# A mixture-of-experts layer on one core: the first half product of the next item issued ahead of the present item's down product

## The chip, the cores and the metric

The kernel runs on 1 core of one Trainium2 chip. The metric is the device time of one execution in microseconds (us). A kernel's time is the median of several executions.

## The reference, cut to what matters

One layer over 1024 tokens of width 1024, all in float32. A mixer (adaptive norm, a gated linear recurrence, a spatial gating unit, an output projection) is followed by a mixture of 32 experts, of which each token takes 4. The change touches only the experts:

```python
logits = (hf @ router_w).astype(jnp.float32) + router_b.astype(jnp.float32)
top_logit, top_e = lax.top_k(logits, TOP_K)          # 4 of 32
gates = jax.nn.softmax(top_logit, axis=-1)
...
def expert_block(args):
    xb, e = args
    gu = xb @ w_gu[e] + b_gu[e]                      # 1024 -> 2 x 1024
    g, lin = jnp.split(gu, 2, axis=-1)
    g = jnp.minimum(g, SWIGLU_LIMIT)
    lin = jnp.clip(lin, -SWIGLU_LIMIT, SWIGLU_LIMIT)
    act = g * jax.nn.sigmoid(SWIGLU_ALPHA * g) * (lin + 1.0)
    return act @ w_down[e] + b_down[e]               # 1024 -> 1024
```

The results are weighted by the gates and added up by token.

## The kernel before

The engines run one program each and meet at semaphores. Up to some 470 us the mixer and the router run; then come the experts, and after them a last norm.

**Items and units.** The tokens of an expert are sorted on the chip into units of 32 tokens, and up to four units make an item. With these inputs there are 47 items with 143 units for 32 experts. The items of one expert follow each other, and a register loop runs over the items (on TensorE `Fori(0, last_item)`, L1342 and on). Item `g` has its own number of units, read from a table.

**Weights.** An expert has 12 chunks of 1 MB: chunks 0 to 7 of the gate/linear weights (each an eighth of the 1024 inputs) and chunks 8 to 11 of the down weights. Each chunk has one place in on-chip memory, so the next expert's chunk can come only when the present expert is done with that place. SyncE issues all chunks in order (`load_chunk`, L458), and before each group of four it waits for one counter: `freed[0]` for chunks 0 to 3, `freed[1]` for 4 to 7, `freed[2]` for 8 to 11. Each counter goes up once per item, on TensorE, and SyncE waits for the value that belongs to the last item of an expert. Biases follow chunk 3.

**TensorE's order.** For one item (`gate_and_linear_of`, L1290) it multiplies the first half of the inputs (chunks 0 to 3) for all units, one after the other, then the second half (chunks 4 to 7) for all units. Unit `u` accumulates in bank `u`. The first unit waits for each chunk (`w_arrived`); the others find it there. The first matmul of the second half raises `freed[0]`. Then `down_of` (L1323) issues eight small matmuls of a token list (`make_list`, L1142, its first one raises `freed[1]`), the down product of each unit (`down`, L1206, which waits for `at_made`, the turned activation of that unit, from the third unit on for a drained bank, and in the first unit for chunks 8 to 11), and four small matmuls (`repeat_rows`, L1155, which raises `freed[2]`). So the loop body is: down product of item `g`, then both halves of item `g + 1`.

**The other engines.** VectorE, per item: it turns the gathered rows of the next item (`block_rows`), makes the one-hot matrix for a later token list (`make_onehot`), activates each unit (`activate`, L1820: drains the bank, which raises `lin_biased`, applies limits and the gate, turns the result), takes the repeated rows and makes indices and gates for later items (`rows_here`, `make_idx`, `make_gates`), reads a list (`read_list`), and drains each down result (`result`, L1841). ScalarE makes the sigmoid and the modulated rows `izT` of the next item (`modulate`; its first half waits for `freed[0]` and raises `z_made[0]`, its second half for `freed[1]`). GpSimd gathers the rows of a later item and adds each unit's result into the accumulator in memory by an indirect transfer. The transfers of SyncE and GpSimd have a queue each and share 16 DMA engines.

Of the kernel before, what the change touches and what calls it, by code (L numbers as in the profile page):

```python
# [17 lines left out]
ALU = mybir.AluOpType  # L18
# [24 lines left out]
SEMW = 16  # L43
# [108 lines left out]
def build(nc, ins, out):  # L152
# [9 lines left out]
    with ExitStack() as ctx:  # L162
# [178 lines left out]
        w_arrived = [sem(f"w_arrived{q}") for q in range(CHUNKS)]  # L341
# [10 lines left out]
        freed = [sem(f"freed{c}") for c in range(3)]  # L352
# [32 lines left out]
        def by_units(eng, units, u, body):  # L385

            with eng.If_lt(units, u + 1):
                eng.nop()
            with eng.Else():
                body()  # L390
                eng.nop()
# [516 lines left out]
        def _(pe):  # L908
# [233 lines left out]
            def make_list(n, release=None):  # L1142

                pe.wait_ge(hot_made, n)
                if not (isinstance(n, int) and n == 1):
                    pe.wait_ge(list_read, n - 1)
                for t in range(TT):
                    values = first6[:, t, :] if isinstance(n, int) and n == 1 else cur6[:, t, :]
                    last = pe.matmul(psum[:, 6, 0:6], onehot[:, t, :], values,  # L1149
                                     start=(t == 0), stop=(t == TT - 1), skip_group_check=True)  # L1150
                    if t == 0 and release is not None:
                        last.then_inc(release, 1)
                last.then_inc(list_made, 1)

            def repeat_rows(n, release=None):  # L1155

                pe.wait_ge(list_read, n)
                if not (isinstance(n, int) and n == 1):
                    pe.wait_ge(rows_taken, n - 1)
                for u in range(UMAX):  # L1160
                    ins_ = pe.matmul(psum[:, 7, 6 * u:6 * u + 6], repeat[:, u, :, :].rearrange("p i n -> p (i n)"),
                                     lst_b, start=(u == 0), stop=True, skip_group_check=True)
                    if u == 0 and release is not None:
                        ins_.then_inc(release, 1)
                ins_.then_inc(rows_repeated, 1)
# [3 lines left out]
            before_ = pe.alloc_register("before_")  # L1169
            expert = pe.alloc_register("expert")  # L1170
            arrived = pe.alloc_register("arrived")
            level = pe.alloc_register("level")

            def load_word(turn, i):
# [2 lines left out]
            def begin_item():  # L1177
                pe.reg_alu(expert, loaded[0], 0, ALU.max)
                pe.reg_alu(units, loaded[1], 1, ALU.max)
                pe.reg_alu(before_, loaded[2], 0, ALU.max)  # L1180
                pe.reg_mul(arrived, expert, SEMW)
                pe.reg_add(arrived, arrived, SEMW)

            def wait_unit(sem_, n):

                pe.reg_add(level, before_, n)
                pe.wait_ge(sem_, level)

            def gate_and_linear(u, half, release=None, first=False, between=None):

                for k in range(4 * half, 4 * half + 4):
                    if u == 0:
                        pe.wait_ge(w_arrived[k], SEMW if first else arrived)
                    rhs = gu_slab(k).rearrange("p (a n) -> p a n", a=2)
                    for j in range(4):
                        last = pe.matmul(psum[32 * j:32 * j + 32, u, :].rearrange("p (a n) -> p a n", a=2),  # L1196
                                         izT[:, k, u * UNIT:(u + 1) * UNIT], rhs[:, :, 256 * j:256 * j + 256],
                                         start=(k == 0), stop=(k == KT - 1), skip_group_check=True)
                        if release is not None and k == 4 * half and j == 0:
                            last.then_inc(release, 1)  # L1200
                    if between is not None:
                        between(k % 4)
                if half == 1:
                    last.then_inc(gu_made, 1)
# [77 lines left out]
            by_units(pe, units, 1, first_1b)  # L1282
            make_list(4)
            by_units(pe, units, 2, first_2b)
            repeat_rows(4)
            by_units(pe, units, 3, first_3b)
            total = item_count(pe)
            last_item = pe.snap(total - 1)

            def gate_and_linear_of(g):  # L1290

                pe.wait_ge(z_made[0], g + 1)
                gate_and_linear(0, 0)

                def first_3():
                    gate_and_linear(3, 0)

                def first_2():
                    gate_and_linear(2, 0)
                    by_units(pe, units, 3, first_3)  # L1300

                def first_1():
                    gate_and_linear(1, 0)
                    by_units(pe, units, 2, first_2)

                by_units(pe, units, 1, first_1)
                pe.wait_ge(z_made[1], g + 1)
                gate_and_linear(0, 1, release=freed[0], between=lambda k: load_word(g + 1, k) if k < 3 else None)

                def second_3():  # L1310
                    gate_and_linear(3, 1)

                def second_2():
                    gate_and_linear(2, 1)
                    by_units(pe, units, 3, second_3)

                def second_1():
                    gate_and_linear(1, 1)
                    by_units(pe, units, 2, second_2)

                by_units(pe, units, 1, second_1)

            def down_of(g):  # L1323

                make_list(g + 5, release=freed[1])
                down(0)

                def down_3():
                    down(3)

                def down_2():
                    down(2)
                    by_units(pe, units, 3, down_3)

                def down_1():
                    down(1)
                    by_units(pe, units, 2, down_2)

                by_units(pe, units, 1, down_1)
                repeat_rows(g + 5, release=freed[2])  # L1340

            with pe.Fori(0, last_item) as g:  # L1342
                down_of(g)
                begin_item()
                gate_and_linear_of(g + 1)
            down_of(last_item)


        @block.vector
        def _(dve):  # L1350
# [314 lines left out]
            def read_list(n):  # L1665

                dve.wait_ge(list_made, n)
                dve.tensor_copy(lst_b, psum[:, 6, 0:6]).then_inc(list_read, 1)
# [135 lines left out]
            with dve.Fori(0, total) as g:  # L1804
# [10 lines left out]
                e = item_value(dve, IT_E, g, 0, NE - 1)  # L1815
                bias_at = dve.snap((e % 2) * BIAS)
                block_rows(g + 1)
                make_onehot(g + 3)

                def activate(u):  # L1820

# [43 lines left out]
                rows_here(g + 4, step)  # L1865
                make_idx(g + 2, step)
                make_gates(g + 2, step)
                read_list(g + 5)
                step(dve.tensor_copy(gate_cur, gate_of[:, bass.ds(g * UMAX, UMAX)]))
                dve.wait_ge(acc_out, prior * SEMW + SEMW * TT)  # L1870
                result(0)
# [10 lines left out]
                    by_units(dve, units, 2, result_2)  # L1882

                by_units(dve, units, 1, result_1)
                assert count_[0] == STEPS

            dve.wait_ge(fing_in, SEMW)
# [30 lines left out]
```

## Time and profile before

| what | us |
|---|---|
| median of 3 runs | 2158.96 (2157.0 to 2162.47) |
| the profiled execution | 2157.87 |
| its span, first to last instruction | 2156.2 |
| TensorE matmul busy in it | 1965.7 (91%) |
| VectorE, ScalarE, GpSimd busy | 1000.4, 355.8, 506.2 |
| DMA moved | 527.11 MB, mean 244 GB/s |

The profile is of one execution. Its span is 1.7 us shorter than that execution's time. In the timeline one gate/linear product is a run of matmuls at line L1196 (64 records for a unit), one down product a run at L1216 (64 records for a unit); L1149 and L1161 are the small matmuls around them. "[x <-DMA name]" behind a row is the idle time of the engine before it and what ended it.

### The profile page before, as it was taken

How to read it: one execution, taken by the hardware profiler on the slowest of the kernel's cores; microseconds unless marked ns; L12 is line 12 of the kernel's file. 1: busy time of each engine (PE TensorE's matmuls, PEld its weight loads, DVE VectorE, ACT ScalarE, POOL GpSimd, SP SyncE). 2: the span in 40 equal slices, each digit the busy share in tenths (PEclk: the TensorE clock that was granted, in tenths of full speed). 3: DMA queues.
4: the chain of work that ended last, by engine and by line, in shares of the span. 5: the costliest groups of instructions: out<-in, count | busy, mean ns of one | idle time of the engine just before them, and what ended most of it. 6: DMA issues, size and time to landing. Idle time of an engine off the chain costs nothing.

```text
span 2156.2 us, 51729 instructions
## 1 busy us (share of the span) xinstructions
PE 1965.7 (91%) x20251; PEld 803.9 (37%) x20252; DVE 1000.4 (46%) x2259; ACT 355.8 (17%) x729; POOL 506.2 (23%) x536
## 2 busy tenths in 40 slices
PE   3998999978999999999998879879999998999994
PEld 2443444433334434434433223324334333333341
DVE  6437756345435544445444334344344444443544
ACT  3025311221011111011111101111011111111113
POOL 3000022022313222312323121322213232332231
PEclk9998999988999999999998889999999999999997
DMA  9332226322737739475799999799999779973355
GB/s 329 125 117 79 71 85 195 137 109 105 235 88 241 268 83 336 143 262 182 238 393 387 404 385 401 253 393 400 390 393 382 270 271 397 384 275 94 108 189 183
DMA packets 128947, 527.11 MB, mean 244 GB/s; under 512 B 17185, under 2 KB 47921, under 8 KB 79761
## 3 DMA queue, kind: packets, MB, share of 16 engines
q1 hardware_dynamic: 95344, 470.39, 56.4%
q0 software_dynamic: 33568, 56.29, 11.3%
q8 instruction: 19, 0.31, 0.1%
q14 instruction: 16, 0.12, 0.0%
HBM read 494.22 MB, written 32.38 MB: 244 GB/s over the span
## 4 chain that ended last, share of the span: by engine, by line
PE 73%; DMA 16%; DVE 5%; SPq 3%; ACT 2%; issue 1%; POOL 1%; DVEq 0%; POOLq 0%; ACTq 0%
PE psum L1196 39%; PE psum L1216 19%; DMA big<-in_exp_w_gu_dram 10%; PE psum L1105 5%; PE psum L949 5%; DMA big<-in_exp_w_down_dram 4%; PE psum L1042 2%; SPq L458 2%; DMA big<-in_w_in_dram 1%; PE psum L989 1%; DVE big L1447 1%; PE psum L1149 0%; SPq L439 0%; DVE r L1892 0%; DVE gacc L1385 0%
## 5 line engine op out<-in xcount | busy, mean ns | idle before, releaser
L1196 PE MATMUL psum<-big,r 128*32 128x512 f32 x9152 | 1029.0, 607 | 62.0 <-DMA big<-in_exp_w_gu_dram 54.3
L1196 PEld LDWEIGHTS psum<-big,r 128*32 128x32 f32 x9152 | 292.0, 112 | 751.3 <-issue 651.8
L1216 PE MATMUL psum<-big,r 128*32 128x256 f32 x9152 | 511.7, 382 | 25.2 <-DMA big<-in_exp_w_down_dram 13.2
L1216 PEld LDWEIGHTS psum<-big,r 128*32 128x32 f32 x9152 | 292.2, 110 | 222.9 <-DMA big<-in_exp_w_down_dram 20.9
L849 ACT ACTIVATE r<-r,shift 128x128 f32<-128x128 f32 x376 | 154.2, 480 | 1008.4 <-PE psum L1196 953.5
L645 POOL COPY gather_idx<-r 128x4 int32 (+1 forms) x48 | 9.0, 188 | 1040.1 <-DVE r L1682 1040.1
L1824 DVE TENSOR_TENSOR r<-psum,r 128x256 f32<-128x256 f32 x143 | 60.6, 424 | 410.2 <-PE psum L1196 409.6
L656 POOL DMA_INDIRECT acc_rows<-r,scatter_idx x143 | 228.7, 1599 | 77.8 <-POOL scatter_idx L687 39.0
L648 POOL DMA_INDIRECT r<-hs_rows,gather_idx x192 | 191.9, 999 | 85.3 <-issue 44.8
L1784 DVE STREAM_TRANSPOSE r<-r 128x1024 f32<-128x1024 f32 x47 | 97.8, 2080 | 169.6 <-DMA r<-hs_rows,gather_idx 112.2
L949 PE MATMUL psum<-r,big 128*128 128x512 f32 x384 | 167.8, 597 | 2.9 <-DMA big<-in_w_in_dram 2.9
L1844 DVE TENSOR_TENSOR r<-psum,r 128x256 f32<-128x256 f32 x143 | 60.7, 425 | 219.8 <-PE psum L1216 206.6
L856 ACT ACTIVATE r<-r 128x256 f32<-128x256 f32 x143 | 59.6, 417 | 404.9 <-DVE r L1830 404.9
L1105 PE MATMUL psum<-big,r 128*128 128x512 f32 x256 | 112.2, 594 | 0.8 <-DMA big<-in_w_out_dram 0.6
L949 PEld LDWEIGHTS psum<-r,big 128*128 128x128 f32 x384 | 73.2, 192 | 94.3 <-issue 91.2
L1839 DVE STREAM_TRANSPOSE r<-r 128x256 f32<-128x256 f32 x143 | 93.5, 654 | 4.9
L1835 DVE TENSOR_TENSOR r<-r 128x256 f32<-128x256 f32 x143 | 60.9, 426 | 50.4 <-ACT r L856 50.4
L1847 DVE SCALAR_TENSOR_TENSOR r<-r,g1row,g_rows 128x256 f32<-128x256 f32 x143 | 69.4, 485 | 5.1
L1105 PEld LDWEIGHTS psum<-big,r 128*128 128x128 f32 x256 | 47.8, 190 | 59.2 <-issue 57.8
L1385 DVE SCALAR_TENSOR_TENSOR gacc<-big,cact,gacc 128x512 f32<-128x512 f32 x84 | 63.1, 752 | 3.0
L1837 DVE TENSOR_TENSOR r<-r 128x256 f32<-128x256 f32 x143 | 60.8, 425 | 4.9
L598 POOL TENSOR_TENSOR r<-r,big 128x512 f32<-128x512 f32 x8 | 12.0, 1497 | 217.0 <-DVE r L1539 217.0
(265 smaller groups left out, 973.3 us busy)
## 6 DMA issues: line engine op xcount, KB each, us to landing
big<-in_exp_w_gu_dram SPq DMA_DIRECT2D x256, 1024.0 KB, 10.8
big<-in_exp_w_down_dram SPq DMA_DIRECT2D x128, 1024.0 KB, 14.1
big<-in_ada_w_dram SPq DMA_DIRECT2D x12, 2048.0 KB, 12.9
r<-in_x_dram SPq DMA_DIRECT2D x16, 512.0 KB, 12.6
big<-in_w_in_dram SPq DMA_DIRECT2D x4, 2048.0 KB, 20.1
r<-in_exp_b_gu_dram SPq DMA_DIRECT2D x128, 64.0 KB
big<-in_w_out_dram SPq DMA_DIRECT2D x2, 2048.0 KB, 13.3
hs_rows<-r POOLq DMA_DIRECT2D x8, 512.0 KB, 2.9
```

The lines of the kernel that those rows point to most:

```text
L648: pool.indirect_dma_start(z_quarters[:, u, :], None, hs_quarters, bass.IndirectOffsetOnAxis(ap=gather_idx[:, u:u + 1], axis=0)).then_inc(r ...
L656: pool.indirect_dma_start(acc_quarters, bass.IndirectOffsetOnAxis(ap=scatter_idx[:, u:u + 1], axis=0), y_sb[:, u, :], None, bounds_check=4 ...
L849: ins_ = act.activation(izT[:, k, :].rearrange("p (u n) -> p u n", u=UMAX), z_blocks[:, :, k, :], ACT.Identity, bias=shift2[:, 1, k:k + 1] ...
L949: last = pe.matmul(b, w[:, k, m * P:(m + 1) * P], zT[:, k, th * 512:(th + 1) * 512], start=(k == 0), stop=(k == KT - 1))
L1105: last = pe.matmul(b, src[:, ct % CT, t * P:(t + 1) * P], ring(("wout", dh))[:, ct, :], start=(ct == 0), stop=(ct == 2 * CT - 1))
L1196: last = pe.matmul(psum[32 * j:32 * j + 32, u, :].rearrange("p (a n) -> p a n", a=2), izT[:, k, u * UNIT:(u + 1) * UNIT], rhs[:, :, 256 * ...
L1216: ins_ = pe.matmul(psum[32 * i:32 * i + 32, 4 + u % 2, 0:256], actT[:, u, f, :], down_slab(f)[:, 256 * i:256 * i + 256], start=(f == 0), s ...
L1385: ins_ = dve.scalar_tensor_tensor(out=a, in0=w[:, k, :], scalar=cact[:, k:k + 1], in1=a, op0=ALU.mult, op1=ALU.add)
L1784: dve.transpose(z_blocks, z_quarters.rearrange("p u (n k) -> p u k n", k=KT)).then_inc(z_blocked, 1)
L1835: dve.tensor_tensor(gsig_sb[:, u % 2, :], gate_u, sig_sb[:, u % 2, :], ALU.mult).then_inc(gsig_made, 1)
L1839: dve.transpose(actT[:, u, :, :], act_sb[:, u % 2, :].rearrange("p (n k) -> p k n", k=KT)).then_inc(at_made, 1)
L1847: dve.scalar_tensor_tensor(out=y_sb[:, u, :], in0=y_sb[:, u, :], scalar=gate_cur[:, u:u + 1], in1=g2_rows[:, :], op0=ALU.mult, op1=ALU.mul ...
```

## The change

On TensorE the first unit's first half product of item `g + 1` is taken out of `gate_and_linear_of` and put into a new function, `begin_next`, which runs ahead of the down product of item `g`. It has its own register for the chunks' arrival (`arrived_next`), since the next item can belong to the next expert, and it waits for `z_made[0]`, for the drained bank 0 (`lin_biased`), and chunk by chunk for chunks 0 to 3. `repeat_rows` now stands at the head of the loop body, for a list one item earlier, and raises `freed[1]`; `make_list` stands behind the down product and raises `freed[2]`. On VectorE `make_onehot` goes behind `make_gates`, and `read_list` behind the down results. The last item has nothing moved ahead of its down product.

```diff
--- before.py
+++ after.py
@@ -1169,6 +1169,7 @@
             before_ = pe.alloc_register("before_")
             expert = pe.alloc_register("expert")
             arrived = pe.alloc_register("arrived")
+            arrived_next = pe.alloc_register("arrived_next")
             level = pe.alloc_register("level")
 
             def load_word(turn, i):
@@ -1181,6 +1182,11 @@
                 pe.reg_mul(arrived, expert, SEMW)
                 pe.reg_add(arrived, arrived, SEMW)
 
+            def next_expert():
+                pe.reg_alu(expert, loaded[0], 0, ALU.max)
+                pe.reg_mul(arrived_next, expert, SEMW)
+                pe.reg_add(arrived_next, arrived_next, SEMW)
+
             def wait_unit(sem_, n):
 
                 pe.reg_add(level, before_, n)
@@ -1190,7 +1196,7 @@
 
                 for k in range(4 * half, 4 * half + 4):
                     if u == 0:
-                        pe.wait_ge(w_arrived[k], SEMW if first else arrived)
+                        pe.wait_ge(w_arrived[k], SEMW if first else arrived if half else arrived_next)
                     rhs = gu_slab(k).rearrange("p (a n) -> p a n", a=2)
                     for j in range(4):
                         last = pe.matmul(psum[32 * j:32 * j + 32, u, :].rearrange("p (a n) -> p a n", a=2),
@@ -1282,15 +1288,18 @@
             by_units(pe, units, 1, first_1b)
             make_list(4)
             by_units(pe, units, 2, first_2b)
-            repeat_rows(4)
             by_units(pe, units, 3, first_3b)
             total = item_count(pe)
             last_item = pe.snap(total - 1)
 
+            def begin_next(g):
+
+                next_expert()
+                pe.wait_ge(z_made[0], g + 1)
+                wait_unit(lin_biased, 1)
+                gate_and_linear(0, 0)
+
             def gate_and_linear_of(g):
-
-                pe.wait_ge(z_made[0], g + 1)
-                gate_and_linear(0, 0)
 
                 def first_3():
                     gate_and_linear(3, 0)
@@ -1322,7 +1331,6 @@
 
             def down_of(g):
 
-                make_list(g + 5, release=freed[1])
                 down(0)
 
                 def down_3():
@@ -1337,13 +1345,17 @@
                     by_units(pe, units, 2, down_2)
 
                 by_units(pe, units, 1, down_1)
-                repeat_rows(g + 5, release=freed[2])
 
             with pe.Fori(0, last_item) as g:
+                repeat_rows(g + 4, release=freed[1])
+                begin_next(g + 1)
                 down_of(g)
+                make_list(g + 5, release=freed[2])
                 begin_item()
                 gate_and_linear_of(g + 1)
+            repeat_rows(last_item + 4, release=freed[1])
             down_of(last_item)
+            make_list(last_item + 5, release=freed[2])
 
 
         @block.vector
@@ -1815,7 +1827,6 @@
                 e = item_value(dve, IT_E, g, 0, NE - 1)
                 bias_at = dve.snap((e % 2) * BIAS)
                 block_rows(g + 1)
-                make_onehot(g + 3)
 
                 def activate(u):
 
@@ -1865,7 +1876,7 @@
                 rows_here(g + 4, step)
                 make_idx(g + 2, step)
                 make_gates(g + 2, step)
-                read_list(g + 5)
+                make_onehot(g + 3)
                 step(dve.tensor_copy(gate_cur, gate_of[:, bass.ds(g * UMAX, UMAX)]))
                 dve.wait_ge(acc_out, prior * SEMW + SEMW * TT)
                 result(0)
@@ -1882,6 +1893,7 @@
                     by_units(dve, units, 2, result_2)
 
                 by_units(dve, units, 1, result_1)
+                read_list(g + 5)
                 assert count_[0] == STEPS
 
             dve.wait_ge(fing_in, SEMW)
```

## Rows read from the trace of the kernel before

**Rows 1.** The page: slices of DMA, queue of GpSimd's transfers, chain by line.

```profile
DMA  9332226322737739475799999799999779973355
...
q0 software_dynamic: 33568, 56.29, 11.3%
...
PE psum L1196 39%; PE psum L1216 19%; DMA big<-in_exp_w_gu_dram 10%; PE psum L1105 5%; PE psum L949 5%; DMA big<-in_exp_w_down_dram 4%; PE psum L1042 2%; SPq L458 2%; DMA big<-in_w_in_dram 1%; PE psum L989 1%; DVE big L1447 1%; PE psum L1149 0%; SPq L439 0%; DVE r L1892 0%; DVE gacc L1385 0%
```

**Rows 2.** Waits of TensorE in the expert products: us in total, times, longest.

```profile
PE psum L1196 <- DMA big<-in_exp_w_gu_dram: 54.3, 35, 3.7
...
PE psum L1216 <- DMA big<-in_exp_w_down_dram: 13.2, 13, 1.8
...
PE psum L1216 <- DVE r L1839: 7.6, 3, 3.1
...
PE psum L1216 <- DVE r L1844: 4.3, 1, 4.3
```

**Rows 3.** Table by stretches: us, busy (instructions) by engine, clock, DMA share, GB/s.

```profile
1059.00:1381.00 322.00, 277.05 (x3144) 99.79 (x3136) 127.85 (x324) 42.28 (x105) 76.10 (x77) 0.92 1.02 387
1397.00:1684.00 287.00, 266.83 (x3252) 103.36 (x3248) 127.57 (x326) 39.51 (x98) 74.22 (x74) 0.98 1.02 387
1754.00:1898.00 144.00, 135.58 (x1666) 52.69 (x1656) 67.09 (x174) 21.77 (x54) 37.75 (x38) 0.99 1.02 386
1381.00:1397.00 16.00, 16.00 (x192) 6.12 (x196) 5.74 (x12) 0.00 (x0) 7.50 (x8) 1.00 0.26 49
```

**Rows 4.** Timeline of TensorE, 1441 to 1488: start, us, operation, count, idle before.

```profile
1441.33 1.94 PE L1196 MATMUL psum<-big,r 128*32 128x512 f32 x8 [1.43 <-DMA big<-in_exp_w_gu_dram]
...
1447.51 25.10 PE L1196 MATMUL psum<-big,r 128*32 128x512 f32 x232 [1.68 <-DMA big<-in_exp_w_gu_dram]
...
1472.82 14.02 PE L1216 MATMUL psum<-big,r 128*32 128x256 f32 x256
```

**Rows 5.** Timeline of TensorE: products of other items.

```profile
1069.11 10.57 PE L1216 MATMUL psum<-big,r 128*32 128x256 f32 x192
...
1111.51 27.67 PE L1196 MATMUL psum<-big,r 128*32 128x512 f32 x256
...
1517.46 26.70 PE L1196 MATMUL psum<-big,r 128*32 128x512 f32 x232 [3.53 <-DMA big<-in_exp_w_gu_dram]
```

**Rows 6.** L458, down chunks issued from 1153.6, 1487.0, 1558.5, 1632.3, 1877.9: issue to landing.

```profile
DMA to landing us min/median/max: 6.0/10.2/13.9
...
DMA to landing us min/median/max: 8.9/13.1/16.5
...
DMA to landing us min/median/max: 8.3/12.5/16.0
...
DMA to landing us min/median/max: 6.6/10.8/14.5
...
DMA to landing us min/median/max: 12.2/16.1/19.0
```

**Rows 7.** L458, chunk 1 of experts 9, 22, 28, issued at 1091.6, 1570.3, 1814.8.

```profile
DMA to landing us min/median/max: 10.4/10.4/10.4
...
DMA to landing us min/median/max: 10.5/10.5/10.5
...
DMA to landing us min/median/max: 16.8/16.8/16.8
```

**Rows 8.** L458, four down chunks issued at 953.0 to 954.3 on an empty queue.

```profile
DMA to landing us min/median/max: 4.8/9.2/13.3
```

**Rows 9.** Table by stretches around 1804, where TensorE waits and goes on.

```profile
1800.00:1804.00 4.00, 0.84 (x12) 0.10 (x8) 0.00 (x0) 0.00 (x0) 3.01 (x2) 1.00 1.10 322
1804.20:1807.40 3.20, 3.20 (x20) 0.85 (x16) 3.18 (x3) 0.00 (x0) 0.00 (x0) 0.50 1.00 339
```

**Rows 10.** VectorE: the one-hot matrix by lines; end of a first down result.

```profile
L1776 DVE TENSOR_TENSOR r<-r 128x1024 bf16 x50 | 61.1, 1222 | 0.3
...
1412.11 0.49 DVE L1847 SCALAR_TENSOR_TENSOR r<-r,g1row,g_rows 128x256 f32<-128x256 f32 x1
```

## The prediction, as it went on record before the change was timed

> **What bounds the kernel now.** I read the page's slices first, then the chain, the waits of TensorE, the table by stretches, and last the timeline of single items with the landings of the weight transfers.
>
> The slices show the DMA engines at 7 to 9 tenths from slice 20 to slice 35, with gaps of a slice [rows 1]. The chain puts 58% of the span on the two expert products (L1196 and L1216) and 14% on the weight transfers [rows 1]. So two resources share the bound, and the table by stretches says where. In three stretches, 1059 to 1381, 1397 to 1684 and 1754 to 1898 us, the 16 DMA engines are full (share 1.02, 386 to 387 GB/s), 753 us in all; between them DMA falls to 0.26 and TensorE is busy for all of it (16.00 of 16.00 us) [rows 3]. In the three full stretches DMA is the bound: whatever makes its queue run empty there makes the kernel longer by that much.
>
> The waits of TensorE are small: 54.3 us for gate/linear weights, 13.2 us for down weights, and for the activation of the first unit, which the change covers, 7.6 us in three places, the longest 3.1; one more wait of 4.3 us is for a down bank, in the first item [rows 2]. The reader is to see that the direct aim of the change is worth 11.9 us at most.
>
> **The sizes.** A four-unit item shows them. Its chunk 3 (the last of the first half of the weights) arrives at 1447.51, the down product starts at 1472.82 and takes 14.02 us, 3.50 a unit; 256 matmuls, so 64 a unit [rows 4]. A gate/linear product of four units that waits for nothing takes 27.67 us [rows 5]: the half product of one unit is an eighth of it, 3.46 us, and one chunk of that 0.87.
>
> **The change, part by part.**
>
> *The moved half product.* Nothing is added: the 32 records of 3.46 us go from behind the down product to ahead of it, in 46 items. In place of a saving there are three new waits ahead of the down product: the next item's modulated rows (z_made), the drained bank 0 (lin_biased), and chunks 0 to 3 of the next item's expert. Behind them, in TensorE's order, stands the whole down product; behind that the release of the down weights (freed[2], for which SyncE's queue of transfers waits), VectorE's results and GpSimd's scatters.
>
> Within one expert (15 of the 46 places) the chunks are there already: no wait. At a border between experts they are not. Chunks 0 to 3 of the next expert are released when the second half of the present product begins, so on an empty queue the first lands some 4.8 us after that and the others about 3 apart [rows 8], nearly 14 us for all, while TensorE has 3.5 us per unit left. For four units that suffices; for three it is about even, and short where the queue is full; for one or two it is short by far. Now TensorE has the down product for that time; afterwards it stands in front of it.
>
> Whether this costs time is decided by the DMA queue. Follow it from chunk 3 of expert e to chunk 8 of e+1 (its first down chunk, released by the down product of e). With the change, all of this lies in series on TensorE: the last chunk 0.87; the down product of the item before, 3.5 a unit (n units); the rest of the first half, 3 × 3.46 = 10.4; the second half, 13.9; the list matmuls, 0.3; the moved half product, 3.46; the down product, 14.0; then 5.1 from release to landing on an empty queue (4.8 and 0.3 of issuing) [rows 4, 8]. The sum is 48.0 + 3.5 n for an expert of one four-unit item. There are five of these in the full stretches; their down products start at 1139, 1473, 1544, 1618 and 1864, of the form of the one shown [rows 4].
>
> Before the change the same way took, with the down chunks issued at 1153.6, 1487.0, 1558.5, 1632.3 and 1877.9 and the first landing 6.0, 8.9, 8.3, 6.6 and 12.2 us later [rows 6]:
> - experts 9 to 10, n = 3: chunk 1 landed at 1091.6 + 10.4 = 1102.0, chunk 3 some 6.2 us after chunk 1 (1441.33 to 1447.51 in the item shown) [rows 4, 7], so 1108.2 to 1159.6, 51.4. After: 58.5. Loss 7.1.
> - 18 to 19, n = 1: 1447.5 to 1495.9, 48.4 [rows 4, 6]. After: 51.5. Loss 3.1.
> - 20 to 21, n = 2: 1517.5 to 1566.8, 49.3 [rows 5, 6]. After: 55.0. Loss 5.7.
> - 22 to 23, n = 3: 1570.3 + 10.5 + 6.2 = 1587.0 to 1638.9, 51.9 [rows 6, 7]. After: 58.5. Loss 6.6.
> - 28 to 29, n = 3: 1814.8 + 16.8 + 6.2 = 1837.8 to 1890.1, 52.3 [rows 6, 7]. After: 58.5. Loss 6.2.
>
> Together 28.7 us, lost because the DMA queue runs empty just before chunk 8 of these five experts; within a full stretch nothing gives it back. At borders behind three units the way from chunk 3 to chunk 8 is 0.9 + 10.5 + 5.1 = 16.5 us against some 16.3 now: nothing. Behind one or two units it is 2.7 us or more shorter than the queue needs: nothing.
>
> *The ends.* In the first item the half product fills the wait for activation and most of the 4.3 us for the bank [rows 2]; 3 us gained, of which I keep 2, because the first full stretch starts earlier by that. At the restart after the pause at 1381 TensorE comes later behind the queue's last chunk than now, because the two-unit down product (7.0 us) may then stand in the way of the first half that releases the next chunks: between 0 and 7.0, I take +2. Behind the last full stretch TensorE alone sets the end: the first down product there stands behind a moved half (3.5 later), the last one does not (3.5 back): 0. The waits for activation of the two one-unit items and the 13.2 us for down chunks lie in full stretches, and what covers them gains nothing there.
>
> *The clock.* Where TensorE waited chunk by chunk (0.84 busy of 4.00 us before 1804), the next 3.2 us ran at 0.50 of the clock, 1.2 instead of 2.4 GHz: 1.6 us of work lost [rows 9]. The new waits are longer and stand in front of the down product. In the five sums above that would add 1.6 each, 8 us if it strikes all; nothing if none. I take 4. The Trainium skill, "TensorE: Matmul & The Clock Gate", section "HAM oscillation", says that short batches of matmuls parted by waits for DMA throw the engine back to half clock; this trace agrees, with 0.50 after the waits at 1800, and the page speaks against the change.
>
> *The rest.* VectorE's make_onehot (1.22 us) goes from ahead of the activation to ahead of the first down result, which ended at 1412.60, some 6.3 us after the product [rows 10]; it is then at 7.7, and the first who needs it, the third unit's down product, starts no sooner than 3.5 + 7.0 = 10.5 us after. Cost nothing; without that cover 1.2 per item of three or more units. read_list goes behind the results, and TensorE asks for it a whole product later: nothing. repeat_rows and make_list exchange places, with one call each as before. The waits for z_made and lin_biased could bite in the two one-unit items, by between 0 and 3.1 us each (the longest wait for VectorE there is [rows 2]); both stand at borders where the chunks come later, so 0. GpSimd's gathers hang on make_idx, which stays behind the activations. The loads of later chunks keep their order in SyncE's queue, and only freed[2] moves.
>
> Sum: 28.7 - 2 + 2 + 4 = +33 us on the profiled execution of 2157.9 (span 2156.2 and 1.7 around it), which lies 1.1 us below the median of 2159.0. Forecast: 2192 us.
>
> **Rivals.**
> 1. *Only the covered waits count, faster.* If chunks 0 to 3 came in time at the borders, 7.6 + 4.3 us would go [rows 2]: 2147. For it: these waits are real. Against: chunk 3 at 1517.46 came 3.53 us after TensorE stood ready for it, with the whole down product of the item before already behind it [rows 5]. It decides where the next expert's chunk 3 lands before the present product ends. 6%.
> 2. *Same.* The pauses at the five places come, but the time is won back elsewhere: 2159. It needs DMA to have slack in the stretches, and they show 1.02. 7%.
> 3. *The pauses are partly used.* The gathers and scatters run on another queue, 11.3% of the span [rows 1], or 244 us over 47 items, 5.2 us per item. What of this moves into the five pauses lightens the stretch behind them. At 4 us in each place: 2192 - 20 = 2172. Against: they hang on VectorE's steps, not on the queue. 20%.
> 4. *The clock strikes everywhere.* All five sums (+4 more) and the borders behind three units in full stretches, which have no slack (nine of the form of the one at 1069 [rows 5], 1.6 each, 14): 2192 + 18 = 2210. For it: the waits grow from at most 3.7 to over 10 us. Against: behind three units they stay short. It is what the page named above lets one expect. 17%.
>
> The forecast has 50%, with its own range 2180 to 2204: the five terms hang on landings that I read to 1 us each, and on the clock's 0 to 8.
>
> The range for 8 in 10 runs from 2165 (rival 3 with more absorbed) to 2216 (rival 4 and 6 more). Less than 0.3%, or 6.5 us, can't be told from no change here. Faster 0.06, same 0.07, slower 0.87.
>
> **What would show it.** Right: rows of TensorE with long waits "<-DMA big<-in_exp_w_gu_dram" directly after L1161 and before L1216, over 10 us at borders behind one and two units; the DMA share below 1 just before the down chunks at the five places; chunk 8 of expert 29 some 27 to 31 us later than 1890; the waits for L1839 gone. Wrong: down products that start right behind the moved half at the borders (rival 1), DMA shares of 1.0 through all three stretches (rivals 1 and 2), or shorter landings behind the pauses (rival 3).

## The result, and the profile after

| | us |
|---|---|
| after, median of 8 runs | 2206.07 (2200.5 to 2210.54) |
| before, 8 runs beside it | 2158.99 (2156.7 to 2165.48) |
| ratio | 1.0214 [1.0197, 1.023] |
| profiled span after | 2204.1 (before 2156.2) |

The change made the kernel 47 us slower, where 33 were forecast. The time lies inside the range, 2 us above the likeliest case's own range. This is the page of the kernel after: DMA by slices, GpSimd's transfers, the chain by line (gate/linear product now L1202, down product L1222) [rows 1].

```profile
DMA  9332216332747558367899999799999779973355
...
q0 software_dynamic: 33568, 56.29, 11.7%
...
PE psum L1202 37%; PE psum L1222 22%; DMA big<-in_exp_w_gu_dram 14%; PE psum L1105 5%; PE psum L949 4%; PE psum L1042 2%; DMA big<-in_w_in_dram 1%; SPq L458 1%; PE psum L989 1%; PE psum L1149 1%; DVE big L1459 1%; SPq L439 0%; DVE r L1904 0%; DVE gacc L1397 0%; SPq L448 0%
```

The share of the gate/linear transfers rose from 10% to 14%, that of the down transfers is gone (4% before). The waits of TensorE, total, times and longest, tell the same [rows 2]:

```profile
PE psum L1202 <- DMA big<-in_exp_w_gu_dram: 111.9, 48, 13.5
...
PE psum L1222 <- DVE r L1855: 6.7, 2, 5.4
```

The waits for the first unit's activation (7.6 us) and for down chunks (13.2) are gone, as the change wanted; the second line is the wait for a down bank, 4.3 before and now 6.7 in two places. The waits for gate/linear chunks doubled, from 54.3 to 111.9, and the longest from 3.7 to 13.5. Where they stand, the timeline of TensorE shows at the first of the five places, experts 9 to 10 (columns as in [rows 4]):

```profile
1102.63 0.25 PE L1161 MATMUL psum<-g1row,r 128*128 128x6 bf16 x4
1102.82 1.06 PE L1202 MATMUL psum<-big,r 128*32 128x512 f32 x8
1104.46 1.06 PE L1202 MATMUL psum<-big,r 128*32 128x512 f32 x8 [0.58 <-DMA big<-in_exp_w_gu_dram]
1106.95 1.07 PE L1202 MATMUL psum<-big,r 128*32 128x512 f32 x8 [1.42 <-DMA big<-in_exp_w_gu_dram]
1109.97 1.06 PE L1202 MATMUL psum<-big,r 128*32 128x512 f32 x8 [1.95 <-DMA big<-in_exp_w_gu_dram]
1110.85 12.23 PE L1222 MATMUL psum<-big,r 128*32 128x256 f32 x192
1123.02 0.35 PE L1149 MATMUL psum<-g1row,r 128*128 128x6 bf16 x8
1123.30 24.24 PE L1202 MATMUL psum<-big,r 128*32 128x512 f32 x224
1147.47 0.26 PE L1161 MATMUL psum<-g1row,r 128*128 128x6 bf16 x4
1147.66 3.64 PE L1202 MATMUL psum<-big,r 128*32 128x512 f32 x32
1151.12 14.00 PE L1222 MATMUL psum<-big,r 128*32 128x256 f32 x256
1165.04 0.35 PE L1149 MATMUL psum<-g1row,r 128*128 128x6 bf16 x8
```

Read it downwards as the prediction's series. TensorE is at the moved half from 1102.8, waits for each chunk, has chunk 3 at 1109.97, and only then runs the three-unit down product that before stood ahead of that wait. It takes 12.23 us instead of 10.57 [rows 5]. The rest follows without a gap, and the release of the down weights comes at 1165.0. Behind one unit, at experts 10 to 11, the wait is far longer, and the down product of a single unit, 3.5 us by the forecast, takes 4.76 behind it:

```profile
1182.67 1.93 PE L1202 MATMUL psum<-big,r 128*32 128x512 f32 x8 [13.52 <-DMA big<-in_exp_w_gu_dram]
...
1194.06 4.76 PE L1222 MATMUL psum<-big,r 128*32 128x256 f32 x64
```

Yet this long wait costs nothing. The release behind it lets chunk 8 of expert 11 be issued at 1199.0, while chunk 7 lands only at 1203.8, so the queue never runs empty: chunk 0 of expert 11 comes 11.1 us later than before the change, and chunk 8 of expert 11 comes 11.0 later.

The table by stretches shows the other side: the five stretches between the landing of chunk 7 and the issue of chunk 8 (columns as in [rows 3]), and at the end the first 3.3 us of the 12.23 us down product.

```profile
1160.80:1165.30 4.50, 4.50 (x88) 2.60 (x80) 1.03 (x3) 0.00 (x0) 3.70 (x3) 1.00 0.50 58
1507.60:1511.00 3.40, 3.40 (x72) 1.90 (x60) 0.86 (x3) 0.00 (x0) 2.96 (x2) 1.00 0.67 77
1587.30:1589.60 2.30, 2.30 (x48) 1.28 (x40) 0.10 (x1) 0.00 (x0) 1.56 (x1) 1.00 0.48 58
1666.30:1670.80 4.50, 4.50 (x91) 2.54 (x82) 0.96 (x3) 0.00 (x0) 3.78 (x3) 1.00 0.52 58
1927.50:1931.60 4.10, 4.10 (x83) 2.31 (x76) 0.95 (x3) 0.00 (x0) 3.39 (x3) 1.00 0.55 64
...
1111.00:1114.30 3.30, 3.30 (x40) 1.72 (x32) 0.00 (x0) 0.00 (x0) 2.26 (x4) 0.50 1.03 417
```

In all five TensorE is busy without a break and no weight is under way: 58 to 77 GB/s, what GpSimd's transfers move, instead of 386. Before the change there was no such pause: chunk 8 was issued 2 to 9 us before chunk 7 landed. These are the 4.5 us ahead of its issue at the first place:

```profile
1149.10:1153.60 4.50, 4.50 (x89) 2.57 (x84) 1.02 (x3) 0.00 (x0) 3.22 (x4) 1.00 1.02 403
```

In the table after the change, the last row has a granted clock of 0.50, 1.2 instead of 2.4 GHz, right behind the wait [rows 9]. The down chunks that end these pauses, from issue to landing (L458, issued at 1165.3, 1511.0, 1589.6, 1670.8, 1931.6) [rows 6, 8]:

```profile
DMA to landing us min/median/max: 6.1/9.8/12.9
...
DMA to landing us min/median/max: 5.9/9.5/12.7
...
DMA to landing us min/median/max: 6.0/9.7/12.8
...
DMA to landing us min/median/max: 5.8/9.5/12.7
...
DMA to landing us min/median/max: 6.1/9.8/12.9
```

From the landings of each chunk, after against before: chunk 3 of expert 9 comes 2.7 us late, chunk 8 of expert 10 11.8 late, and so on to chunk 8 of expert 29, 47.6 late (1937.7 for 1890.1); the last down product ends 48.6 late. The five ways from chunk 3 to chunk 8 hold 41.1 of it:

| from expert | before | forecast after | after | loss forecast | loss measured |
|---|---|---|---|---|---|
| 9 | 52.2 | 58.5 | 61.4 | 7.1 | 9.2 |
| 18 | 48.4 | 51.5 | 54.2 | 3.1 | 5.8 |
| 20 | 49.5 | 55.0 | 58.5 | 5.7 | 9.0 |
| 22 | 52.1 | 58.5 | 61.7 | 6.6 | 9.6 |
| 28 | 52.2 | 58.5 | 59.7 | 6.2 | 7.5 |

### The profile page after: what moved, and what is told of

Same layout as the page of the kernel before. It is cut to its first block, busy times and chain, and to the rows that moved or that the text cites. A ratio compares the mean times of both kernels' runs of the same rounds, so it can differ in the third digit from the quotient of the medians.

```text
span 2204.1 us, 51859 instructions
## 1 busy us (share of the span) xinstructions
PE 1975.5 (90%) x20247; PEld 807.7 (37%) x20248; DVE 1005.7 (46%) x2259; ACT 354.9 (16%) x729; POOL 532.4 (24%) x536
## 4 chain that ended last, share of the span: by engine, by line
PE 73%; DMA 16%; DVE 5%; SPq 2%; ACT 2%; issue 1%; POOL 1%; DVEq 0%; POOLq 0%; ACTq 0%
PE psum L1202 37%; PE psum L1222 22%; DMA big<-in_exp_w_gu_dram 14%; PE psum L1105 5%; PE psum L949 4%; PE psum L1042 2%; DMA big<-in_w_in_dram 1%; SPq L458 1%; PE psum L989 1%; PE psum L1149 1%; DVE big L1459 1%; SPq L439 0%; DVE r L1904 0%; DVE gacc L1397 0%; SPq L448 0%
## 5 line engine op out<-in xcount | busy, mean ns | idle before, releaser
L1202 PE MATMUL psum<-big,r 128*32 128x512 f32 x9152 | 1039.6, 607 | 119.9 <-DMA big<-in_exp_w_gu_dram 111.9
L1202 PEld LDWEIGHTS psum<-big,r 128*32 128x32 f32 x9152 | 285.8, 111 | 777.8 <-issue 657.7
L1222 PE MATMUL psum<-big,r 128*32 128x256 f32 x9152 | 518.4, 387 | 6.7 <-DVE r L1855 6.7
L1222 PEld LDWEIGHTS psum<-big,r 128*32 128x32 f32 x9152 | 301.5, 113 | 242.6 <-issue 43.1
L648 POOL DMA_INDIRECT r<-hs_rows,gather_idx x192 | 220.3, 1147 | 85.3 <-issue 44.8
L1855 DVE TENSOR_TENSOR r<-psum,r 128x256 f32<-128x256 f32 x143 | 60.7, 424 | 375.1 <-PE psum L1222 364.9
L1846 DVE TENSOR_TENSOR r<-r 128x256 f32<-128x256 f32 x143 | 60.8, 425 | 52.2 <-ACT r L856 52.2
## 6 DMA issues: line engine op xcount, KB each, us to landing
big<-in_w_in_dram SPq DMA_DIRECT2D x4, 2048.0 KB, 20.2
```

What stands on the lines that cost most here:

```text
L648: pool.indirect_dma_start(z_quarters[:, u, :], None, hs_quarters, bass.IndirectOffsetOnAxis(ap=gather_idx[:, u:u + 1], axis=0)).then_inc(r ...
L1222: ins_ = pe.matmul(psum[32 * i:32 * i + 32, 4 + u % 2, 0:256], actT[:, u, f, :], down_slab(f)[:, 256 * i:256 * i + 256], start=(f == 0), s ...
L1846: dve.tensor_tensor(gsig_sb[:, u % 2, :], gate_u, sig_sb[:, u % 2, :], ALU.mult).then_inc(gsig_made, 1)
```

## The experiments

Theory A is the forecast's: the wait for the next expert's chunks 0 to 3, put ahead of the down product, holds up the release of the down weights, and the queue runs empty. Against it stand: the new order costs by itself (the later list matmuls and releases, the later one-hot matrix, the half product's 3.5 us ahead of the down product), and only some borders matter.

**The half product back behind the down product, all else as changed** (e1), and three versions that choose by item: ahead only if the next item has the same expert (e2), only behind four units (e3), only behind fewer than four (e4).

```diff
 with pe.Fori(0, last_item) as g:
     repeat_rows(g + 4, release=freed[1])
-    begin_next(g + 1)
     down_of(g)
+    begin_next(g + 1)
     make_list(g + 5, release=freed[2])
```

e2 to e4 put `begin_next` into both places under a test: e2 `arrived_next - arrived < 1`, e3 and e4 `units < UMAX`.

> The moved half product is put back behind the down product; everything else of the change stays (its three waits, repeat_rows ahead and make_list behind the down product, make_onehot and read_list later). Theory A (the waits for the next expert's chunks 0 to 3 stand ahead of the down product and so delay the release of the down weights): all of the loss goes, 2156 to 2162 us. Rival B (the moved list and one-hot steps cost it): still 2195 to 2206. Rival C (half clock behind long waits): as A, since the long waits go.

Measured: 2196.71, ratio 1.0186 [1.0162, 1.021].

> The half product goes ahead of the down product only where the next item belongs to the same expert (15 of 46 places), behind it at the 31 borders between experts. Theory A: no wait for chunks is left ahead of a down product, so nothing is lost; and in the four items before whose down product waited for down chunks in front of a stretch that TensorE alone sets (0.9, 2.7, 0.8 and 3.0 us) the half product fills the wait: 2148 to 2156. Rival B: 2195 to 2206. Rival D (the order itself costs, wherever it is used): a third of the loss, 2170 to 2176.

Measured: 2178.05, 1.0095 [1.0081, 1.0109].

> The half product goes ahead of the down product only in items of four units, behind it in all others. No long wait for chunks arises, only the 3.5 us of the half product stand ahead of the release of the down weights at the five four-unit borders. Theory A: the five places lose 3.6 us less the slack that the landing of the down chunk had there (0.5, 3.4, 2.8, 1.1, 6.7): some 7 in all, 2162 to 2170. Rival C (the loss is half clock behind long waits): no loss, 2157 to 2161.

Measured: 2194.83, 1.0175 [1.0158, 1.0193].

> The reverse: ahead of the down product only in items of one to three units, behind it in items of four. The long waits for chunks are all there, but the five four-unit down products are not late by a half product of their own. Theory A: the way from chunk 3 to chunk 8 at the five places is 44.5 + 3.5 n us, a loss of 0 to 2.9 each, some 11, and 1.7 each for half clock, less some 5 for waits for down chunks that are filled: 2168 to 2182. Rival C (half clock behind long waits is all of the loss): 2200 to 2207.

Measured: 2224.08, 1.0306 [1.0289, 1.0322].

All four lie above theory A's ranges, by 22 to 42 us, and e1 lies in rival B's (2195 to 2206). The waits of e1 show a new cost:

```profile
PE psum L1222 <- DVE r L1855: 48.7, 34, 7.1
PE psum L1202 <- DMA big<-in_exp_w_gu_dram: 48.0, 31, 3.0
```

The waits for chunks are back at 48.0, but a new one of 48.7 us in 34 places stands at L1855, the drain of a down bank, 1.4 us in the mean and 1.3 without the longest, in items of three or more units. It is the price that the prediction gave for the one-hot matrix "without that cover": with the half product behind, the down product starts 3.5 us sooner, and VectorE, busy with the one-hot matrix, has not drained the first result when the third unit wants the bank. These four kernels took away a cover with the thing to be tested. Where the half product stood behind, they also raised `freed[2]` only after it; e5 mends both at once, so the 39 us between e1 and e5 are parted only in part. Before chunk 3 of expert 9, ahead of the full stretches, e1's landings are already 20.2 us late, and there the waits for the activation and the bank grew by as much, from 6.2 to 25.3 us. Behind it 13.1 more are lost up to chunk 0 of expert 30, by the bank or by the later release.

**Both mended**: `make_onehot` stands ahead of the activations again, and `make_list` directly behind the down product, in all four forms: behind (e5), same expert (e6), the change itself (e7), four units (e8).

```diff
     block_rows(g + 1)
+    make_onehot(g + 3)
...
     make_gates(g + 2, step)
-    make_onehot(g + 3)
...
-    begin_next(g + 1)
     down_of(g)
     make_list(g + 5, release=freed[2])
+    begin_next(g + 1)
```

The last lines are e5's; e7 has the first two edits alone.

> The half product stands behind the down product and behind make_list, which releases the down weights; make_onehot is back ahead of the activation. Of the change there stay the three waits as such, the exchange of repeat_rows and make_list, and the later read_list. Theory A (the half product and its waits for chunks, standing ahead of the release of the down weights, cost the time; make_onehot costs only where that half product no longer covers it, which is what the run with the half product behind and make_onehot late showed as 1.3 us of wait for a down bank in 34 items): 2155 to 2161. Rival B (the moved list steps cost it): 2180 or more.

Measured: 2158.02, 1.0002 [0.9986, 1.0017], inside A's range: with the half product behind, and the rest of the change in place but for the later one-hot matrix, the time is that of before. The order of the lists and releases costs nothing. The waits for a drained bank (L1856 here) fell from 34 to one, the 4.3 us of the first item [rows 2]:

```profile
PE psum L1222 <- DVE r L1856: 4.2, 1, 4.2
```

> The change as it is, but make_onehot ahead of the activation as before the change. Theory A: with the half product ahead of the down product the later make_onehot was covered, so nothing or little is won: 2199 to 2207. Rival B (the later make_onehot carries the part of the loss beyond the forecast): 2188 to 2195.

Measured: 2201.27, 1.0195 [1.0171, 1.0218], inside A's range: of the 47 us, the later one-hot matrix holds 4.8 by the medians, and the intervals of the two ratios overlap.

> The half product ahead of the down product only where the next item belongs to the same expert; at borders behind make_list; make_onehot ahead of the activation. Theory A: no loss, and waits for down chunks of 0.9, 2.7, 0.8 and 3.0 us in four items go, three of them in front of a stretch that TensorE alone sets: 2149 to 2156. Rival D (the order costs wherever it is used): 2170 or more.

Measured: 2142.84, 0.9933 [0.9916, 0.995]: 15.7 us faster than before, and 6 below the expected range. Ahead in the places where the chunks are there already, the half product keeps its gain. Its waits:

```profile
PE psum L1203 <- DMA big<-in_exp_w_gu_dram: 48.9, 31, 2.8
...
PE psum L1223 <- DMA big<-in_exp_w_down_dram: 8.7, 8, 1.4
```

By the landings of chunk 0, 5.4 us are won by expert 1 and 6.6 by expert 2 (the first items come two to an expert); expert 25 is 12.7 early, expert 30 17.8. At these two the steps are 3.5 and 3.7 (from chunk 11 of the expert before), and there waits for down chunks of 1.4 and 1.4 us each in the kernel before (at 1681 and 1684, 1896 and 1898) have gone: they lay at the ends of the full stretches, where the queue then pauses anyway, so what is won there stays. The other 4 us are won in small steps that were not traced.

> The half product ahead of the down product only in items of four units, in all others behind make_list; make_onehot ahead of the activation. No long wait for chunks stands ahead of a down product, but 3.5 us stand ahead of the release of the down weights at the five four-unit borders. Theory A: 3.6 us less the slack of the landing there (0.5, 3.4, 2.8, 1.1, 6.7), some 7 in all: 2160 to 2168. Rival C (all the loss is half clock behind long waits): 2155 to 2159.

Measured: 2183.80, 1.0116 [1.0094, 1.0139], outside both ranges: 25 us lost by the medians, 30 in the profiled execution. 28.9 of these are lost at the same five places (5.0, 4.1, 6.6, 6.7, 6.5, from chunk 3 to the chunk 0 that follows chunk 8); ahead of them 2.1 are won. The timeline of the last of the five, experts 28 to 29:

```profile
1874.51 11.37 PE L1202 MATMUL psum<-big,r 128*32 128x512 f32 x104 [0.16 <-DMA big<-in_exp_w_gu_dram]
1885.81 0.26 PE L1161 MATMUL psum<-g1row,r 128*128 128x6 bf16 x4
1887.05 1.07 PE L1202 MATMUL psum<-big,r 128*32 128x512 f32 x8 [0.98 <-DMA big<-in_exp_w_gu_dram]
...
1895.05 1.93 PE L1202 MATMUL psum<-big,r 128*32 128x512 f32 x8 [2.05 <-DMA big<-in_exp_w_gu_dram]
1896.75 16.08 PE L1222 MATMUL psum<-big,r 128*32 128x256 f32 x256
1912.77 0.35 PE L1149 MATMUL psum<-g1row,r 128*128 128x6 bf16 x8
```

Here nothing waits ahead of the down product of the item before, so TensorE comes early to the four-unit item, and the half product moved ahead of that item's own down product waits for chunks 0 to 3 of expert 29. Chunk 3 lands at 1895.0, chunk 8 of the same expert at 1919.3, 24.3 us later: the last piece of the half product 1.7, a down product of 16.1, the list and the issue 0.2, and 6.3 to land. Before the change the same two landings were 17.5 apart (1872.6 and 1890.1). The prediction held that four units suffice for chunks 0 to 3 to arrive; with the queue full they do not, and the short way from chunk 3 to chunk 8 was counted for three units only. The cause is A's wait, by a second way that the expectation left out.

**Fewer than four units alone** (e9), in the mended form.

```diff
-    begin_next(g + 1)
+    with pe.If_lt(units, UMAX): begin_next(g + 1)
     down_of(g)
     make_list(g + 5, release=freed[2])
+    (else) begin_next(g + 1)
```

> The moved half stands ahead of the down product only where the present item has fewer than four units; behind it after four units. The one-hot matrix is back ahead of the activation. Theory A (the wait for chunks 0 to 3 ahead of the down product holds up the release of the down chunks): with four units nothing stands ahead of the down product, but the way from chunk 3 of an expert to chunk 8 of the next still holds the down product of the item before: 44.5 us + 3.5 a unit, so at the five places +3.6, 0, +2.2, +3.1, +2.7 = 11.6 over the kernel before, 1.6 more each where that down product runs at half clock (8), and up to 1.6 at each of nine borders behind three units (14), with a few us back in the waits for down chunks: 2172 to 2188 us. Rival F (the wait costs only behind four units, since only e8's five places were seen to lose): 2150 to 2160.

Measured: 2182.47, 1.0104 [1.008, 1.0129], +22, inside A's range and against the rival that only four units count. The five ways from chunk 3 to chunk 8 are 5.4, 2.7, 4.8, 3.7 and 2.6 us longer than before, 19.2 in all, where 11.6 and up to 8 for the clock were expected. The two halves of the change cost 25 and 22 alone, and 43 together (e7). That this nearly adds up is chance: by the five ways it is 32.6 (e8) and 19.2 (e9) against 42.8 (e7), since e8's second way is not that of e7.

**No weight traffic** (e10, e11): only expert 0's weights are loaded, and all experts use them; TensorE's waits for chunks (not shown) ask for these alone.

```diff
     for q in range(CHUNKS):
-        if q % 4 == 0:
-            sp_.wait_ge(freed[q // 4], done)
-        load_chunk(e, q)
```

> The kernel before with the weights of expert 0 alone loaded; all other experts multiply by these, so their results are left out. No wait for weights is left in the expert loop. TensorE alone bounds it: 2157 less the 67 us of waits for weights and what the half clock behind them takes (82 us at half clock in the expert loop, up to 41): 2045 to 2090. All theories agree here; it is the base for the next run.

Measured: 2053.17 us, 0.9513 of the kernel before [0.9489, 0.9537], inside the range.

> The changed kernel with the weights of expert 0 alone loaded, as in the run before. Theory A (the loss is all in the weight transfers): no slower than that run, and faster by 2 to 10 us, since the waits for the activation of the first unit are covered. Rival G (the new order costs on TensorE itself: waits for the modulated rows or the drained bank at items of one and two units, or the later one-hot matrix): slower than that run by more than 10 us.

Measured: 2054.80, 0.9511 [0.9487, 0.9535]. The two medians are 1.6 us apart and their intervals overlap. Not slower, so the loss needs the weight transfers; but not faster either, which A had wrong. The waits of the kernel before without traffic:

```profile
PE psum L1212 <- DVE r L1835: 8.1, 3, 3.1
...
PE psum L1212 <- DVE r L1840: 4.3, 1, 4.3
```

and of the changed one:

```profile
PE psum L1198 <- ACT r L845: 7.1, 2, 3.8
PE psum L1218 <- DVE r L1851: 6.7, 2, 5.4
```

The 12.4 us that the change covers come back as 13.8 us of others: for the modulated rows in the two one-unit items (3.3 and 3.8), and for a down bank. In this form the change had nothing to win even with all weights in place.

**The wait alone taken away** (e12): all weights are loaded, the half product stands ahead in all 46 places, but multiplies by the present expert's down chunks.

```diff
 if u == 0:
-    pe.wait_ge(w_arrived[k], ...)
+    pe.wait_ge(w_arrived[8 + k if resident else k], ...)
+if u == 1 and half == 0 and not first:
+    pe.wait_ge(w_arrived[k], arrived)
...   (the second half of the first unit waits for chunks 0 to 3 too)
-rhs = gu_slab(k)
+rhs = down chunk k if resident else gu_slab(k)
```

> All weights are loaded and the moved half stands ahead of the down product in all 46 places, with the one-hot matrix ahead of the activation, but the moved half multiplies by the present expert's down chunks, which the down product waits for anyway; the true product of that half of the first unit is left out. The second unit waits for chunks 0 to 3 instead, behind the down product. So work and order stay and one thing goes: the wait for the next expert's chunks ahead of the down product. Theory A: the loss goes. The down products of the five four-unit items still end 3.5 later; their chunk 8 had 1.2, 4.1, 3.5, 1.8 and 7.4 us of queue left at its issue in the kernel before, so 2.3 and 1.7 are lost, 4 in all, and 6 are gained in the first item and up to 7 in waits for down chunks: 2143 to 2160. Rival H (the down product's being 3.5 later is what costs, wait or no wait, 3.5 at each of the five places or at all borders): 2170 to 2205.

Measured: 2160.24, 1.0002 [0.9986, 1.0019], at the upper end of A's 2143 to 2160, and 41 us below e7, from which it differs in that wait and in what the moved half multiplies by. Rival H, that the 3.5 us by which the down product is later cost the time, falls as far as its 2170 to 2205 go. The timeline at experts 18 to 19:

```profile
1470.95 3.64 PE L1212 MATMUL psum<-big,r 128*32 128x512 f32 x32
1474.41 14.00 PE L1232 MATMUL psum<-big,r 128*32 128x256 f32 x256
1488.34 0.35 PE L1149 MATMUL psum<-g1row,r 128*128 128x6 bf16 x8
```

Work and order are those of the change, and chunk 8 of expert 19 lands at 1497.3, 1.4 later than before. At experts 9 to 10 it lands 1.5 late after 1.6 early: 3.1 lost, 2.3 expected. Elsewhere in the full stretches lateness moves by under 2. The five ways are 7.1 us longer than before in sum, against 42.8 in e7, and most of the 7.1 comes back: from chunk 3 of expert 9 to chunk 0 of expert 30, e12 loses 2.8 and e7 46.2. So e12's time is a balance, of 1.6 us won ahead of the five places and 2.8 lost behind. e12 is also 17 us slower than e6, whose gains it could not have in full, since its moved half waits for the present expert's down chunks itself:

```profile
PE psum L1212 <- DMA big<-in_exp_w_down_dram: 19.1, 20, 1.4
```

## Why the prediction was right, and where its sizes were off

**The mechanism: shown.** The same order costs 43 us with the wait for the next expert's chunks (e7), and with as much work but without that wait the time is that of before (e12); behind the down product the half product costs nothing (e5). Between chunk 3 of expert 9 and chunk 0 of expert 30 the three lose 46.2, 2.8 and nothing (1.0 won). Of 48.6 us by which the last down product is late, 2.7 arise ahead of the five places, 41.1 on the five ways, 3.8 between them and 1.0 behind the last. The forecast had 2 won, then 32.7 with the clock, 2 and 0. The time lies in the range because the range was wide; the likeliest case's own range, up to 2204, was missed.

**The five terms: 28.7 forecast, 41.1 measured.** This is the mis-sized step. Before, the five ways took 254.4 us, 1.1 more than I had read; after, 295.5, which is 13.5 more than 48.0 + 3.5n gives. Of these 13.5, 5.9 are the landing: 5.8 to 6.1 us from issue instead of the 4.8 of an empty queue [rows 8]. 5.4 are the down products of the item before, behind the waits at experts 9, 18, 20 and 22 (1.7, 0.9, 1.2, 1.5; 0.1 at 28, whose wait was short). The rest is 2.2. Chunk 8 of expert 29 was to be 27 to 31 late, and is 47.6.

**The clock: +4 forecast.** Those 5.4 belong to it, and were inside its 0 to 8. The time at half clock in the expert loop, summed over the profile's clock record from 500 us on, rose from 79 to 140 us. Most of it lies beside waits for DMA and costs nothing: between the five places and behind them lateness grew by only 4.8 us in sum (48.6 less 41.1 less the 2.7 ahead of the first), and e5, with 116 us at half clock, takes no longer than the kernel before. The cost that I can place, 5.4 us, is a ninth of the whole. The Trainium skill, "TensorE: Matmul & The Clock Gate", section "HAM oscillation", says that batches of matmuls with waits for DMA between them start again at half clock; the trace agrees, with 0.50 behind the wait that ended at 1109.97.

**The ends: 0 forecast.** The last stretch was about right: from chunk 8 of expert 29 to the last product 1.0 is added, where 0 was forecast. The restart, taken as +2, added 0.8 at most (chunk 8 of expert 16 is 15.1 late, chunk 0 of expert 17 15.9). The first item was wrong: 2 us were to be won, and chunk 0 of expert 1 comes 1.0 later. With the one-hot matrix early (e7) it comes 3.5 earlier. So the step "cost nothing" failed in the first item: the first result's start was read from a later item [rows 10], but in the first one VectorE starts the four activations only at 520.0, when the gate/linear product is nearly over (521.7), and the third unit's down product waits 5.42 us for the bank, 3.04 in e7.

**The down waits: "gains nothing there".** Half wrong: e6 shows 3.5 and 3.7 us won at the ends of full stretches. In the change this drowned in the loss.

**The waits for modulated rows: between 0 and 3.1, taken as 0.** With the weights under way it does not show among the waits; without them it was 3.3 and 3.8 (e11), above the bound.

**The rivals.** The first (only the covered waits count) falls at the borders by the rows at 1104 to 1110. Inside an expert the move does win, as e6 shows, but mostly not by these waits: 7.2 us of waits for the first unit's activation are left in e6. The second (same) falls by the pauses. The third (pauses partly used) had its transfers right, DMA shares of 0.48 to 0.67 in the pauses, but little came back: no expert's lateness shrank by more than 2 behind a pause. The fourth (the clock everywhere, 2210) came nearest in time to 2206, yet not by its mechanism: of its 14 us at three-unit borders at most the 3.8 between the five places came.

## What to carry to other kernels

Before work is moved ahead on an in-order engine, look at what it waits for and at which release stands behind it: what counts is not how long the wait is, but whether the transfer queue runs empty before the release behind it. At 1182.67 a wait of 13.5 us cost nothing; at 1104 to 1110 three waits of 4.0 in sum were followed by 9.2 lost on the way from chunk 3 to chunk 8. Write the way from the transfer that is waited for to the transfer that is released for every size of item, and compare each with what the queue needs for what lies between. Where the wait exists only at some places, branch: the same move at the 15 places without it (e6) beat both kernels, 2142.84 us.

## What the runs showed that was not expected

The first down chunk behind a pause landed 5.8 to 6.1 us after its issue at all five places, where an empty queue gave 4.8 [rows 8], and in e9, where the pauses are 0.5 to 1.1 us, 4.6 to 5.6. The length of the pause does not settle it: in e12, behind the one pause of 1.2 us (experts 9 to 10), it took 6.1. In these pauses GpSimd's transfers kept the DMA share at 0.48 to 0.67 with 58 to 77 GB/s. That they are the cause was not tried.
